# Sending the second matrix of the later experts as one transfer

## The edit

From the sixth expert on (e >= 5, in both layers) SP waits for `gu_done` of expert e - 3 alone and sends the second matrix as one transfer of 2 MB (16 KB in each partition) that counts `second_in`; TensorE waits for it ahead of the first half of `gate_up` and has no wait between the halves. Experts 0 to 4 of each layer keep the two halves, with the count for `second_in2` worked out over them alone.

```diff
+IN_HALVES = 5
...
+                elif i == 1 and e >= IN_HALVES:
+                    sp.dma_start(slot((l, e, i), KD), expert_unit(l, i, e)).then_inc(second_in[e % 3], 16)
...
-                    for half in range(2):
-                        sp.wait_ge(M[l][("gu_half", "gu_done")[half]], chunks)
-                        fill_half(l, e, half)
+                    if e < IN_HALVES:
+                        for half in range(2):
+                            sp.wait_ge(M[l][("gu_half", "gu_done")[half]], chunks)
+                            fill_half(l, e, half)
+                    else:
+                        sp.wait_ge(M[l]["gu_done"], chunks)
+                        fill_expert(l, e, 1)
                     fill_expert(l, e, 2)
...
-                        pe.wait_ge(second_in2[e % 3], expert_fills(l, e, 3))
+                        if e < IN_HALVES:
+                            pe.wait_ge(second_in2[e % 3], 16 * (l * len(range(e % 3, IN_HALVES, 3)) + e // 3 + 1))
```

## The program it belongs to

```
hid = silu(t @ w_gate[e]) * (t @ w_up[e])       # 1024 -> 512, twice
out = out + (hid * comb[:, e]) @ w_down[e]      # 512 -> 1024
```

## The kernel as it stood

| what | value |
| --- | --- |
| median of three runs | 793.44 us (791.69 to 796.87) |
| profiled execution: its own time | 791.89 us |
| its span | 790.1 us |
| mean granted TensorE clock | 0.962 |
| TensorE (PE) busy | 705.6 us, 89% |
| VectorE / ScalarE / GpSimd busy | 285.7 / 226.9 / 120.4 us |
| bytes moved by DMA | 282.00 MB, mean 357 GB/s |
| `gate_up` (line 799) on PE | 194.1 us in 3136 instructions, 64 for each chunk |

### Profiler output for the unedited kernel

How to read it: one execution, slowest core, us unless ns; L and a number is a source line. 1 busy time by engine, 2 the same in 40 slices (tenths; PEclk the granted TensorE clock), 3 DMA queues, 4 the chain that set the end, 5 groups by cost and what they waited for, 6 DMA issues and landing times.

```text
span 790.1 us, 22085 instructions
## 1 busy us (share of the span) xinstructions
PE 705.6 (89%) x9477; PEld 458.9 (58%) x9481; DVE 285.7 (36%) x681; ACT 226.9 (29%) x404; POOL 120.4 (15%) x213
## 2 busy tenths in 40 slices
PE   3999999899899999988787988989999999989492
PEld 1678877477466565544444556765656565655251
DVE  1138999931751212110111275147121212112017
ACT  1234658520432222211111244025122222212111
POOL 0021487710011111100000000001110101001000
PEclk9999999889999999988999999999999999999887
DMA  9998953679994999999999999999799999999931
GB/s 310 391 344 246 320 214 107 247 244 356 396 420 180 364 428 425 420 427 424 423 426 426 408 381 388 407 412 422 307 427 422 425 425 423 425 426 424 423 139 55
DMA packets 66618, 282.00 MB, mean 357 GB/s; under 512 B 13693, under 2 KB 14147, under 8 KB 50150
## 3 DMA queue, kind: packets, MB, share of 16 engines
q1 hardware_dynamic: 64274, 274.05, 87.2%
q0 software_dynamic: 1600, 5.70, 2.1%
q10 hardware_dynamic: 676, 1.24, 0.5%
HBM read 278.54 MB, written 3.37 MB: 357 GB/s over the span
## 4 chain that ended last, share of the span: by engine, by line
PE 59%; DMA 19%; DVE 11%; SPq 5%; ACT 3%; issue 2%; DVEq 0%; ACTq 0%
PE bank L799 16%; DMA arena<-in_w_up 13%; PE bank L1079 7%; PE bank L808 7%; PE bank L778 6%; PE bank L837 5%; PE bank L941 5%; DVE t L1432 4%; DMA arena<-in_w_gate 4%; PE bank L642 4%; DMA arena<-in_w_ada 3%; SPq L512 2%; PE bank L661 1%; DVE htm L1426 1%; DVE arena L1426 1%
## 5 line engine op out<-in xcount | busy, mean ns | idle before, releaser
L799 PE MATMUL bank<-arena 128*32 128x256 f32 x3136 | 194.1, 403 | 36.9 <-DMA arena<-in_w_up 29.0
L799 PEld LDWEIGHTS bank<-arena 128*32 128x32 f32 x3136 | 112.3, 116 | 111.7 <-issue 55.9
L1880 DVE SCALAR_TENSOR_TENSOR arena<-arena,bank 128x128 f32<-128x128 f32 x49 | 22.4, 458 | 304.4 <-ACT arena L1374 304.4
L808 PE MATMUL bank<-arena 128*32 128x256 f32 x1568 | 93.6, 379 | 0.0
L2008 POOL TENSOR_TENSOR arena<-t 128x192 f32<-128x192 f32 x51 | 26.5, 520 | 377.5 <-PE bank L778 377.4
L1377 ACT ACTIVATE arena<-bank 128x256 f32<-128x256 f32 x49 | 18.8, 384 | 199.7 <-PE bank L808 199.7
L778 PE MATMUL bank<-htm,arena 128*32 128x256 f32 x1224 | 75.8, 379 | 0.0
L941 PE MATMUL bank<-arena 128*128 128x264 f32 x320 | 73.9, 389 | 1.4 <-ACT arena L1218 1.4
L941 PEld LDWEIGHTS bank<-arena 128*128 128x128 f32 x320 | 59.9, 190 | 13.1 <-ACT arena L1218 1.6
L1374 ACT ACT_TABLE_LOAD x49 | 62.9, 1283 | 1.7 <-issue 0.8
L808 PEld LDWEIGHTS bank<-arena 128*32 128x32 f32 x1568 | 47.5, 110 | 25.2
(11 more groups left out here) (260 smaller groups left out, 637.5 us busy)
## 6 DMA issues: line engine op xcount, KB each, us to landing
arena<-in_w_down SPq DMA_DIRECT2D x32, 2048.0 KB, 24.3
arena<-in_w_ada SPq DMA_DIRECT2D x24, 2048.0 KB, 18.9
arena<-in_w_gate SPq DMA_DIRECT2D x22, 2048.0 KB, 24.6
arena<-in_w_up SPq DMA_DIRECT2D x44, 1024.0 KB, 21.6
arena<-in_w_up SPq DMA_DIRECT2D x10, 2048.0 KB, 19.7
arena<-in_w_gate SPq DMA_DIRECT2D x20, 1024.0 KB, 19.0
arena<-in_w_in_even SPq DMA_DIRECT2D x5, 2048.0 KB, 23.0
arena<-in_w_out_even SPq DMA_DIRECT2D x2, 2048.0 KB, 11.7
```

What stands on the lines that cost most here:

```text
L799: last = mm(GU[C * q:C * (q + 1), :].rearrange("p (a n) -> p a n", a=2), hgc[:, C * k:C * (k + 1)], cols, start=(k == 0), stop=(k == KD - ...
L808: last = mm(Y[C * dq:C * (dq + 1), :], hidt[:, C * q:C * (q + 1)], wd[:, q, 2 * P * dq:2 * P * (dq + 1)], start=(q == 0), stop=(q == 3), t ...
L1880: v.scalar_tensor_tensor(out=hid.rearrange("p (j i) -> p i j", j=KF), in0=columns(silu), scalar=tabs[:, bass.ds(NCH + g, 1)], in1=columns( ...
```

## Forecast, written ahead of the run

PE's chain of waits bounds it: each layer ends at its last waited landing plus PE work. Late start less queue saving gave +1.5 us (layer 0) and +1.4 (layer 1), on 793.44 us: 796.3 us, range 791.0 to 800.5.

## On the chip

New time over old: 1.005, so close to no change.

The changed kernel takes 797.72 us in the median of 14 runs (794.44 to 803.67), the kernel before 793.03 us (789.82 to 796.87, 14 runs). The ratio on record is 1.005, with a 95% interval of 1.0029 to 1.0071: 4.0 us slower, between 2.3 and 5.6. It is not the quotient of the two medians, which lie 4.7 us apart (1.0059). The forecast was +2.9 us and 796.3 us. The change is slower: the interval leaves out 1, and the loss is under 1%.

What follows compares the result with a forecast made beforehand.

Steps and rivals of the forecast that it cites:

- What bounds: Expert stages: each layer ends at the landing of its last waited transfer plus PE work behind; earlier losses are taken back.
- Step 1: Last waiting gate_up of each layer: PE starts at the second half's landing instead of the first's, +2.5 us.
- Step 2: Late gate_up before the change: its slow first half covers the second landing, at most 0.2 us waits, so 2.5 us is lost.
- Step 3: Late gate_up of each layer: length unchanged at 5.35 and 6.54 us, bounds 3.6 and 6.9 us.
- rival A: Late gate_up of both layers runs at full clock: together -1.8 us, 791.6 us; chance 0.20.
- Step 4: Transfer queue: each merged pair saves 0.1 us, 1.0 us in layer 0 and 1.1 in layer 1, bounds 0 to 2.
- Rival D: Weight transfers: a fixed part of each is saved, 0.6 us for each pair, faster by over 1%; chance 0.03.
- Step 5: SP issue of the second matrix: 1.8 us later at no cost, with at least 7.2 us of work left in the queue.
- Step 6: Between the layers: layer 0's delay reaches the end; sign, layer 1's first gate_up starts 1.5 us later than 554.1 us.
- B: Late gate_up of both layers runs at half clock throughout: together +4.8 us, 798.2 us; chance 0.17.
- C: Transfer stream follows PE: each of eight waiting experts adds 1.8 us, 14.4 us in all, 807.8 us; chance 0.07.

Runs made afterwards that it cites:

- e3: Changed kernel, but only experts 5 to 13 of each layer merged, 14 and 15 kept in halves; median 790.38 us, ratio 0.9966 to the kernel before.
- e4: Changed kernel, but only experts 14 and 15 of each layer merged; median 797.3 us, ratio 1.0052 to the kernel before.
- e2: Kernel before with its two half transfers kept, but from the sixth expert on TensorE waits for both ahead of gate_up; median 797.89 us, ratio 1.0059.
- e7: Kernel before once more, no edit, for a second profile; one run, 791.8 us.
- e1: Changed kernel once more, no edit, for a second profile; median 796.16 us, ratio 1.0048 to the kernel before.
- e6: e3 plus unused dummy matmuls ahead of the last waiting expert of each layer; median 791.34 us, ratio 0.9981 to the kernel before.

## Review

### Why the prediction was right, and where it was off

**What bounds** was right: only the last wait of each layer counts. e3 and e4 show it from both sides: nine merged transfers of a layer without the last two gain, the last two alone lose all.

**Step 1** (the start moves by 2.5 us before any saving) was right. e2 has it alone: 198.94 against 196.6 in layer 1, +2.3 us, and 199.29 against 196.35 in layer 0, +2.9. With the saving I gave +1.4 to +1.5. In layer 1 the two profiles show +1.5 and +1.9 (198.07 and 198.52 against 196.6), in layer 0 +3.0 and +1.9 (199.35 and 198.28 against a mean of 196.35). What is over in layer 0's first profile is for the most part lag of the slowest DMA engine, a term that the sum did not have; it moved by up to 1.4 us between the profiles of the two kernels (3.4 to 4.8 us).

**Step 2** (a slow first half hides the second landing) was right, and e3 shows the case without cover: at full clock the pause is 0.45 us. The kernel before shows both: expert 12 of layer 1 took 5.22 us without a pause in its first profile, and in e7 two halves of 1.93 us at full clock with 0.44 us between them. So the cover is there in most executions and not in all.

**Step 3**, the length of the late `gate_up`, is the term that was mis-sized. I took it as unchanged. In layer 0 it is 5.80 and 6.19 us instead of 5.33, and in e2 and e4, which start as late, 6.32 and 6.30: +0.5 to +1.0 us. In layer 1 it is 5.70 twice instead of 6.54 and 6.18: -0.7 us. The two largely cancel in the sum. My reason for "unchanged" was that the standstill ahead keeps its length. That does not hold: in layer 0 it went from 4.42 and 3.16 to 5.61 and 3.89 us; and at 4.23 us (e2) and 6.74 us (e4) the lengths are the same. The part of each late `gate_up` that ran at the lower level is in the trace. These are windows of `gate_up` alone (stretch, PE busy, granted clock, DMA share, GB/s), two of the kernel before, layer 0 and 1, and two of the changed one:

```profile
428.90:432.30 3.40, 3.40 (x38) 0.50 1.06 448
750.70:756.50 5.80, 5.80 (x56) 0.50 0.93 387
...
438.80:443.20 4.40, 4.37 (x44) 0.50 1.02 432
763.30:767.50 4.20, 4.20 (x40) 0.50 0.79 327
```

At half the clock a stretch does half its length of work, so the 3.64 us of a full-clock `gate_up` plus half of the busy time in these stretches should give the length. It gives 5.34, 6.54, 5.83 and 5.74 us; measured are 5.35, 6.54, 5.80 and 5.70. e7 (3.4 and 5.2 us at the lower level) and e1 (5.1 and 4.1) come out as closely. In layer 0 the clock fell 0.8 us behind the start of `gate_up` in the first profile of before, and over 2.3 us ahead of it in the changed kernel, and then stayed down longer behind the start: a longer `gate_up` all the same. In layer 1 it fell about 1 us ahead of the start before and about 2.5 us ahead after, so that more of the slow stretch passed in the wait: that is rival A's mechanism, in part. e1 has one whole case of it, though not at a last wait:

```profile
385.97 3.66 PE L806 MATMUL bank<-arena 128*32 128x256 f32 x64 [3.81 <-DMA arena<-in_w_up]
```

What decides when the clock falls, and for how long, was not tested. The longer `gate_up` of layer 0 is not chance of one execution: all four profiles with the late start have it.

**Step 4** (0.1 us saved for each merged pair) was right: counted to the fastest engine, 0.8 to 1.0 us for nine (e3), 0.6 to 0.9 for ten (the changed kernel, layer 0) and 0.7 to 0.9 for eleven (layer 1), though the nine of e6 give only 0.5 to 0.8. The packets give the reason: in the trace of before, from 620 to 730 us, one of 8 KB takes 313.8 ns on its DMA engine and one of 16 KB 616.3, so two of 8 KB cost 11 ns more; each engine has eight rows of a matrix, 0.09 us. Rival D is out.

**Step 5** (later issue costs nothing) was right: 6.9 us of work left where I gave 7.2, a DMA share of 1.01 from 600 to 733 us, and e2, without the later issue, loses as much. Its sign (no stretch below 0.97 between 570 us and the end of layer 1) fails as written and says nothing against it: in this profile layer 1 begins 11.1 us later, so that the empty stretch from 571 to 575 us still lies ahead of the stream, and the 0.71 from 763 us on lies behind the last issue. **Step 6** (layer 0's delay is handed on whole) was right: 108.5 us for the mixer in every profile of the two kernels, within 0.2. In e1, which begins layer 0 when before does, layer 1 begins at 556.74 us, 2.6 us later where the sign was 1.5; the excess is layer 0's.

**The rivals.** A and B were two values of the one length. Neither came: layer 0 lies between the forecast and B, layer 1 between the forecast and A. C fell by e3.

**The sum**: +2.9 forecast; +4.3 us by the first pair of profiles (3.70 + 0.66), 4.0 by the ratio. Layer 0 gave some 3.2 us instead of 1.5 over the two profiles of each kernel, layer 1 1.0 instead of 1.4. That the total is nearer than its parts is in part luck: the two changes of length, which the sum had at nothing, are +0.7 and -0.7 us in the mean.

### What to carry to other kernels

In a stage that lives on a saturated queue, the size of a transfer matters only where PE waits for the last time: merge the transfers ahead of that point for their small saving (under 1 us for nine here), and keep the one that is waited for last in pieces. A late landing costs its delay plus a change in how long the next burst runs on the lower clock; that second part is as large as many a queue saving and has to be carried as a range. Compare stages from their own first instruction: here 7.5 us of a profile's distance had nothing to do with the change.

### What the runs showed of the hardware beyond that

**Issue stalls in the stages of experts went away with the halves.** Before, SP's issue of a single transfer took up to 6.0 us (6012 ns below) in the stages of experts; here one half of a second matrix in the kernel before, and two lines of its SP queue (start us, us):

```profile
L512 SPq DMA_DIRECT2D arena<-in_w_up x1: 6012/6012/6012, 328.6 to 328.6; - x1
...
367.30 4.63 SPq L507 DMA_DIRECT2D arena<-in_w_down  x1
371.97 4.24 SPq L502 DMA_DIRECT2D arena<-in_w_gate  x1
```

In the changed kernel all 22 merged transfers took about 0.33 us to issue:

```profile
L505 SPq DMA_DIRECT2D arena<-in_w_up x14: 327/328/332, 321.3 to 732.2; - x14
L505 SPq DMA_DIRECT2D arena<-in_w_gate x8: 327/328/336, 290.0 to 709.9; - x8
```

No other transfer of an expert's weights took over 1.4 us to issue there. In e4, where most halves stay, one merged transfer took 3.7 us, so it is the queue ahead that counts and not the transfer's own form. It was worth nothing that the landings show: in e2, with issues of up to 6.8 us, the fastest engine has the last waited half of layer 0 at 195.05 us as before. The issue of `ada` behind the experts of layer 0 took 24.4 us in the changed kernel and 29.1 before, so long queues without halves hold SP up too. Whether the limit is a number of transfers or of packets was not tried.

**The DMA engines drift apart.** In all nine profiles the spread of one transfer's landings over its sixteen engines grows while the queue is full, from some 2 us to between 4 and 6, mostly in steps of 0.8 to 1.7 us. In layer 0 the second step falls between 441 and 448 us, behind the last wait, in eight of them, and at 414 us, ahead of it, in the first profile of the changed kernel: that is 0.8 of the 1.1 us by which this profile starts its last waiting chunk later than e1. The traces point at a cause: each has 56 or 57 packets of instructions (queue q8, 16 KB and some 1.07 us each) among the weights. Of the 31 steps of 0.75 us or more in the stages of experts (330 to 460 and 600 to 760 us), 29 fall between two landings with such a packet in between or up to 0.5 us ahead, as 39% of all pairs of landings there have. That one causes the other was not tested.
